# State products of the Mamba-2 stage one piece later in TensorE's order

### What does this kernel compute?

```python
def reference(x, c, ...):                      # x (2, 4096, 2048), DEPTH = 1
    mod = silu(c) @ w_ada + b_ada              # shift, scale, gate for both halves
    h = rms_norm(x, norm_mix_g) * (1 + scale_m) + shift_m
    q, k, v, xs, z, bmat, cmat, dt_raw = split(h @ w_in)
    attn = rms_norm(moba_attention(q, k, v, rel_bias), attn_norm_g)
    ssm = ssd_mixer(xs, z, bmat, cmat, dt_raw, ...)
    x = x + gate_m * (concat([attn, ssm]) @ w_out)
    h = rms_norm(x, norm_ffn_g) * (1 + scale_f) + shift_f
    x = x + gate_f * conv_ffn(h, w_up, ..., w_down)
    return rms_norm(x, final_norm_g)

def ssd_mixer(xs, z, bmat, cmat, dt_raw, ...):
    xbc = silu(causal_dwconv(concat([xs, bmat, cmat]), conv_w, conv_b))   # width 4
    ...
    states = einsum('bclgn,bgrcl,bclgrp->bcgrpn', Bm, decay_states, X)    # B^T (decay * dt * x)
    ...                                        # states carried over chunks, y_diag + y_off
    y = (y + d_skip * x_h) * silu(z)
    return rms_norm over each group(y) * norm_g
```

### Which lines change?

The state products (D) of a piece are yielded when the projection of the piece four places later has been yielded, instead of three places later. Only the order in the walk changes; buffers, instructions and the other distances stay.

```diff
@@ -1097,8 +1097,8 @@
                     yield ("M",) + p
                     if i >= 2 and PIECES[i - 2][0] in "xB":
                         yield ("T",) + PIECES[i - 2]
-                    if i >= 3 and PIECES[i - 3][0] == "x" and pre_tiles(PIECES[i - 3][2]):
-                        yield ("D",) + PIECES[i - 3]
+                    if i >= 4 and PIECES[i - 4][0] == "x" and pre_tiles(PIECES[i - 4][2]):
+                        yield ("D",) + PIECES[i - 4]
                     if k + 1 < len(UNITS) and k > 0 and j < 2:
                         yield ("W", k + 1, j)
```

### What did one profiled run look like?

One profiled execution on the slowest core, in us unless ns is written; L12 is line 12 of the kernel. 1 busy time (PEld: TensorE's weight loads), 2 busy tenths in 40 slices (PEclk: granted clock), 3 DMA queues, 4 the chain that ended last, 5 costly groups with the idle time before them and its releaser, 6 DMA issues.

```text
span 3341.4 us, 65006 instructions; the slowest of 8 cores (3322.0 to 3341.4 us)
## 1 busy us (share of the span) xinstructions
PE 2902.2 (87%) x20879; PEld 1696.8 (51%) x20879; DVE 1715.2 (51%) x2605; ACT 1253.9 (38%) x2336; POOL 1298.2 (39%) x1569
## 2 busy tenths in 40 slices
PE   0276899999999999998888788558899999999998
PEld 0255545555555555544455454434466666665444
DVE  5555744444444444421655656544477777772115
ACT  0255144443444444444445546434422222220013
POOL 0243545665555655562123414321132222234333
PEclk9988989999999999965999899769999999999999
DMA  9953313232332322231111111643354444436754
GB/s 310 299 148 114 93 54 92 77 97 69 90 85 83 91 69 75 69 96 37 39 42 50 48 39 39 196 160 152 115 201 152 152 152 152 152 133 201 224 167 158
DMA packets 174626, 398.36 MB, mean 119 GB/s; under 512 B 17264, under 2 KB 120544, under 8 KB 154080
## 3 DMA queue, kind: packets, MB, share of 16 engines
q1 hardware_dynamic: 143056, 331.15, 30.9%
q10 hardware_dynamic: 31248, 63.06, 6.4%
HBM read 367.89 MB, written 26.25 MB: 118 GB/s over the span
## 4 chain that ended last, share of the span: by engine, by line
PE 76%; DMA 7%; DVE 6%; ACT 5%; issue 4%; POOL 1%; DVEq 0%; ACTq 0%; SPq 0%; POOLq 0%
PE ps L1915 18%; PE ps L2025 9%; PE ps L726 7%; PE ps L737 6%; PE ps L796 6%; PE ps L1274 6%; PE ps L781 6%; PE ps L1810 4%; PE ps L780 4%; PE ps L746 3%; DMA wstg<-w_u 2%; PE ps L715 2%; PE ps L697 1%; DMA ymix<-yo 1%; DVE cv L1480 1%
## 5 line engine op out<-in xcount | busy, mean ns | idle before, releaser
L1915 PE MATMUL ps<-h2T,wu 128*128 128x342 bf16 x4224 | 614.5, 308 | 1.8 <-DVEq L156 1.8
L864 ACT ACTIVATE PT<-ps,sm 128x384 bf16<-128x384 f32 (+2 forms) x696 | 392.5, 569 | 493.6 <-PE ps L781 395.7
L1915 PEld LDWEIGHTS ps<-h2T,wu 128*128 128x128 bf16 x4224 | 409.3, 97 | 207.0 <-issue 2.1
L937 DVE TENSOR_REDUCE bmax<-ps 128x2 f32<-128x512 f32 x456 | 307.6, 688 | 291.8 <-PE ps L746 288.5
L671 POOL TENSOR_TENSOR bacc<-bacc,bst 128x256 f32<-128x256 f32 x512 | 377.3, 737 | 75.2 <-POOL bst L669 2.6
L669 POOL TENSOR_TENSOR bst<-bst,sc_silu 128x256 f32<-128x256 f32 x512 | 323.8, 633 | 95.4 <-DMA bst<-w_ada 95.2
L1868 POOL CAST wu<-wu 128x2048 bf16<-128x2048 f32 x88 | 167.5, 1904 | 471.4 <-PE ps L1915 414.3
L1274 PE MATMUL ps<-hT,wU 128*128 128x512 bf16 (+1 forms) x1376 | 324.8, 392 | 8.5 <-DVE dts L1442 5.9
L2025 PE MATMUL ps<-wd,aT 128*128 128x512 bf16 x1408 | 304.2, 379 | 0.0
L1480 DVE SCALAR_TENSOR_TENSOR cv<-ubuf,sm,cv 128x512 f32<-128x512 f32 (+1 forms) x258 | 208.0, 806 | 186.1 <-ACT cv L1393 147.7
L1885 ACT ACTIVATE ub<-ps 128x342 f32<-128x342 f32 x264 | 120.6, 457 | 453.6 <-PE ps L1915 453.6
(11 more groups left out here) (244 smaller groups left out, 3602.0 us busy)
## 6 DMA issues: line engine op xcount, KB each, us to landing
wu<-w_up SPq DMA_DIRECT2D x88, 1024.0 KB, 4.9
bst<-w_ada SPq DMA_DIRECT2D x512, 128.0 KB, 2.1
wd<-w_down SPq DMA_DIRECT2D x88, 512.0 KB, 4.7
wstg<-w_u ACTq DMA_DIRECT2D x48, 512.0 KB, 4.1
hTf<-xl SPq DMA_DIRECT2D x22, 1024.0 KB, 13.9
stgS<-w_u SPq DMA_DIRECT2D x36, 512.0 KB, 4.1
wA<-w_ada ACTq DMA_DIRECT2D x16, 1024.0 KB, 17.5
wA<-w_ada SPq DMA_DIRECT2D x16, 1024.0 KB, 19.3
```

Source lines behind the costliest of these rows:

```text
L864: act.activation(out=PT[n % 3][:, lo:hi], in_=score_ps(("S", h, ci, kt))[:, lo:hi], func=AF.Exp, bias=rb31[:, h:h + 1]).then_inc(hd_a.sem, ...
L937: dve.tensor_reduce(out=bmax[:, b0 + 2 * tc:b0 + 2 * tc + 2], in_=ps[:, :].rearrange("p (b t) -> p b t", b=2), axis=AX.X, op=ALU.max).then ...
L1915: mm = pe.matmul(ps[:, 0:UPW], wv[:, kc, :], h2Tv[:, kc, UP0 + part * UPW:UP0 + (part + 1) * UPW], start=(kc == 0), stop=(kc == 15))
```

### How long did it take before?

| | |
|---|---|
| time, median of 3 runs | 3343.11 us |
| time of the profiled execution | 3342.97 us |
| its span, slowest core (core 3) | 3341.4 us |
| spans of all cores | 3322.0 to 3341.4 us |
| TensorE busy | 2902.2 us (87%) |
| VectorE (DVE) busy | 1715.2 us (51%) |
| ScalarE (ACT) busy | 1253.9 us (38%) |
| GpSimd (POOL) busy | 1298.2 us (39%) |
| TensorE busy, 1650 to 1700 us | 46.70 of 50 us |
| TensorE busy, 1850 to 1900 us | 39.28 of 50 us |
| TensorE's granted clock, 1850 to 1900 us | 0.90 |

### What was predicted before the run?

The prediction took TensorE's 27.6 us of waits for Xd in the Mamba-2 stage as the most to be taken away directly. It subtracted 8 us unmixed and 2 us mixed from 3343 us, giving 3333 us, range 3319 to 3343.

### Faster or slower?

The kernel needs nearly the same time, 0.35% less.

The changed kernel took 3327.73 us (median of 6 runs); the kernel before, in the runs beside it, 3341.24 us. The ratio is 0.9965, interval 0.9953 to 0.9976: faster by 12 us (8 to 16 us). One of these six runs (3702 us, the cores of one die at a granted clock of 0.80) and two of the six of the kernel before (3652 and 3454 us) were in a slow state and are left out of the ratio and its interval.

The account below looks back on a forecast made before the run.

Parts of the forecast that it names:

- unmixed waits count in full, 8 us: Units x0, x1, x5 of the Mamba-2 stage: TensorE sets the pace, so 9 waits of about 0.9 us vanish, gaining 8 us.
- mixed waits lie beside the loop of DVE and ScalarE: Mamba-2 stretches with own-tile work: DVE and ScalarE set the 12.15 us pair; TensorE's 1.37 us wait moves to state sum or silu.
- 2 us in the mixed units, from projections at the lower clock: Mixed units: 2 of roughly 19 us of waits gained, as projections run less at the lower clock (4.14 instead of 3.61 us).
- The way to slower that was named: 30 mixed pieces: DVE's Xd of piece i-2 waits 0.4 us for a state product, adding 12 us, to 3355 us; doubted.

### Why was the prediction right, and where its terms were off?

The change lets TensorE multiply the weighted copies of a piece (state products) four pieces behind its projection, in place of three. 3333 us was forecast, 3319 to 3343 us as the range; 3327.73 us was measured. As a gain, 10 us was forecast and 12 us (8 to 16) measured: the forecast set out from 3343 us, and beside these runs the kernel before took 3341.24 us.

**Main cause of the gain.** In the three units of x that run without own-tile work (the decay matrix, products and output of the core's own nine tiles) beside them (x0, x1, x5) TensorE paces the stage, and it stood at the state products until DVE had the weighted copy Xd; with the products one piece later it does not stand there. With the change in these units alone the Mamba-2 stage went from 545.7 to 532.2 us and the kernel gained 8 us (interval 4 to 12); with the change in the other units alone the stage took 545.1 us and the kernel gained nothing (ratio 1.0001, interval 0.9985 to 1.0017).

**The step "unmixed waits count in full, 8 us" was right and a little small.** It was put as 9 waits of 0.9 us, which would end because the copy is over 3 us old when its product comes; it was at least 2.6 us old, and TensorE had no idle time left in these units. On the slowest core of before there were 10 (3 in x0, 4 in x1 and its successor, 3 in x5), 7.7 us of idle time, and the stretches became 10.2 us shorter (76.1 to 69.4 us and 42.5 to 38.9 us). Part of the difference is that a wait cost more than the idle time that the profile shows: with a wait of 0.79 us the state product started 1650.13 - 1648.96 = 1.17 us behind the transposes, without one 1639.37 - 1639.14 = 0.23 us, so the wait cost 0.94 us. Taken in this way, from start to start, the ten waits come to 9.2 us; the last 1.0 us of the 10.2 us was not followed up. The four transposes are recorded with 0.39 us, but work that doesn't wait starts 0.22 to 0.23 us behind their start; a wait shows only from their recorded end on. "Perfetto Trace Analysis" of the Trainium skill, in its section on the lifecycle of a Tensor Engine instruction, says that the profiler estimates the end of a TensorE instruction instead of observing it; these rows agree.

**The step "mixed waits lie beside the loop of DVE and ScalarE" was right.** In that loop DVE goes from the convolution to the gated output, ScalarE squares the output and evicts the next projection, and DVE waits for that eviction. Where own-tile work is mixed in (unit x3), a pair of pieces took 12.15 us before and 12.14 us after, although TensorE's wait of 1.37 us at the state product was gone: TensorE stood 1.66 us for DVE's state sum instead. Over the stage the waits on Xd fell from 27.6 us to none and those on the state sum rose from 13.9 to 37.0 us. Doing ScalarE's square of the output twice, 0.51 us more of ScalarE, lengthened the pair to 12.65 us with TensorE's order as before: the loop through ScalarE sets the pace there. That is shown for this stretch in one profile; of the four mixed units x3, x6 and x7 grew by 1.3 to 2.2 us with the second square and x2 by 0.4 us, where four pairs at 0.5 us would make 2.0 us.

**The step "2 us in the mixed units, from projections at the lower clock" was not borne out.** With the later order in the mixed units alone, TensorE's time at the lower clock level fell from 51 to 65 us to 37 to 58 us (by core), and the stage gained 0.6 us. With the later order in the unmixed units alone the time at the lower clock stayed at 58 to 65 us, and the gain in the stage was all there. And in that pair of pieces of x3 a projection took 4.14 us before, in part at the lower clock, and 3.61 us after, while the pair stayed at 12.15 and 12.14 us. So the clock does not explain the gain. A unit where it may have counted is x4: 14 us of it were at the lower clock before and 7 us after (medians), and it became 1.5 us shorter. In both kernels with the later order in x4 it took 50.5 and 50.8 us (medians), in the three without 52.2 to 52.4 us. But other mixed units moved by about 1 us the other way in single profiles, and with the later order in the mixed units alone the kernel gained nothing within 5 us, so whether the 2 us were there stays open.

**The way to slower that was named** (DVE waiting before Xd for the state product that now stands directly behind the transpose) did not come about, for the reason that the prediction gave. After the change no idle time of DVE stands before Xd on any core: it comes to Xd only behind a convolution of 2.45 us or more, and that convolution began at least 1.7 us after the product had started.

What stays open: the stage became 13.3 us shorter in the medians, 10.2 us of it in the unmixed stretches. The other 3 us lie scattered over units that also moved by about 1 us between kernels that don't differ there (z2, the z unit behind x3, fell from 12.7 to 11.7 us or less in every later profile), so one profile of before does not settle them. Nor do the times: the change in the unmixed units alone gained 8 us (4 to 12) and the whole change 12 us (8 to 16), and these intervals overlap.

### What carries over to other kernels?

A sum of waits on one line (27.6 us) is an upper bound that says nothing on its own; split it by what paces each stretch. Where TensorE is gapless but for that wait, it comes back in full and a little more than the idle time shown; where another loop keeps its period, the wait only moves on to the next instruction that needs that loop. The time of a pair of pieces, before and after (12.15 and 12.14 us in a mixed unit here, 8.75 and 7.80 us in an unmixed one), shows which it was, where the totals do not.

### What did the runs show of the hardware that was not expected?

Less time at the lower clock did not mean less time: with the later order in the mixed units alone, the stage's time at the lower level (granted clock 0.5) fell from 51 to 65 us (by core) to 37 to 58 us, and its length changed by 0.6 us (545.7 to 545.1 us). In a pair of pieces of x3 a projection went from 4.14 to 3.61 us and the pair from 12.15 to 12.14 us. This fits a stage whose mixed units TensorE does not pace; one of them, x4, did become shorter (52.4 to 50.5 us).
